# First stage of a hybrid attention layer: squares summed by column groups, own columns loaded later, hi products first; narrow V product and an end in halves

### Which function is being tuned?

```python
def hybrid_layer(x, c, ...):
    shift, scale, gate = split(silu(c) @ w_ada + b_ada, 3)
    h = rms_norm(x, g_pre) * (1 + scale) + shift          # x: 512 x 1024 float32
    fq, fk, fv, ff, fz, nq, kc, vc, ks, vs, kw, vw, ng, nz = split(h @ w_in)
    o_fox = fox_attention(fq, fk, fv, log_sigmoid(ff + b_forget))   # 8 heads of 64, causal
    o_nsa = compressed, selected and window attention (rope on q, k; 2 kv heads), mixed by sigmoid(ng)
    y = concat(o_fox * silu(fz), o_nsa * silu(nz)) @ w_out
    return x + gate * rms_norm(y, g_post)
```

### What does the change do?

The sums of squares use 32 columns of ones in four column groups, one product per chunk, and VectorE no longer adds pairs of chunks. The constants come in two parts, the identity on ScalarE's queue and the rest later on SyncE's; the own tokens' columns are loaded after the first roots, and their sums, roots and modulation are moved to later chunks. The columns of the adaLN sums come from a product with one column of a folded identity in place of a transpose and a reduction. In the first two chunks all hi by hi products come first. The keep-awake products are 12, 2, 2, 2, 3 and 4 in place of 22, 3, 3 and 6. The native V product uses 64 columns of weights at a time. The gate sum, the gate's transposes and the SiLU product move later in the tail, and the output projection is written to two banks of 256 columns each, the last two chunks half by half.

```diff
-                sp.dma_start(xT[:, k0:k1, :], d["xT"][:, k0:k1, :]).then_inc(x_in[i], 16)
-            sp.dma_start(kon[:, :], d["consts"]).then_inc(kon_in, 16)
+                sp.dma_start(xT[:, k0:k1, :], d["xT"][:, k0:k1, 0:SEQ]).then_inc(x_in[i], 16)
...
+                if u == ("w6", 2):
+                    sp.wait_ge(var_done, NT)
+                    sp.dma_start(x_own[:, :, :], d["xT"][:, :, SEQ:XW]).then_inc(xo_in, 16)
                 if u == ("w6", 5):
+                    sp.dma_start(kon[:, P:K_END], d["consts"][:, P:K_END]).then_inc(kon_in, 16)
...
             act.dma_start(vecT[:, :], d["vec_cols"]).then_inc(cols_in, 16)
+            act.dma_start(ident, d["consts"][:, 0:P]).then_inc(ident_in, 16)
...
+            dve.wait_ge(ident_in, 16)
+            link(dve.tensor_reduce(ident32[:, :], ident.rearrange("p (g t) -> p t g", g=4), AX_X, ALU.add))
             dve.wait_ge(cols_in, 16)
...
-                if j == KD // 2 - 1:
-                    dve.tensor_tensor(o, x_odd, x_odd, ALU.mult).then_inc(sq_added, 1)
-                else:
-                    link(dve.tensor_tensor(o, x_odd, x_odd, ALU.mult))
-                    dve.wait_ge(sq_done, j + 1)
-                    dve.tensor_tensor(o, o, sq_even[:, j % 2, :], ALU.add).then_inc(sq_added, 1)
+                dve.tensor_tensor(sq_odd[:, j % 2, :], x_odd, x_odd, ALU.mult).then_inc(odd_done, 1)
...
-                link(dve.tensor_reduce(ada_col[:, :], MISC_BANK[:, 0:2 * P].rearrange("p (i j r) -> p i j r", i=2, j=4)[:, :, :, 0],
-                                       AX_X, ALU.add))
-                dve.tensor_scalar(shift[:, c:c + 1], ada_col[:, 0:1], vecT[:, V_BSHIFT + c:V_BSHIFT + c + 1], None,
+                dve.tensor_scalar(shift[:, c:c + 1], MISC_BANK[:, 0:1], vecT[:, V_BSHIFT + c:V_BSHIFT + c + 1], None,
                                   ALU.add)
...
-                    last = pe.transpose(MISC_BANK[:, i * P:i * P + P], ada_sb[:, i * P:i * P + P], ident)
+                    last = pe.matmul(MISC_BANK[:, i:i + 1], ada_sb[:, i * P:i * P + P], ident32[:, 0:1], start=True, stop=True)
...
-                return pe.matmul(bank[0][:, :], ones[:, :], src, start=first, stop=last_one)
+                for g in range(4):
+                    last = pe.matmul(bank[0][32 * g:32 * g + 32, 0:P], ones[:, 0:32],
+                                     src.rearrange("p (m g t) -> p g m t", m=NT, g=4)[:, g], start=first, stop=last_one)
+                return last
...
+            keep_awake(12)
+            for j in range(KD // 2):
+                pe.wait_ge(even_done, j + 1)
+                square_sums(sq_even[:, j % 2, :], j == 0, False).then_inc(sq_summed, 1)
+                pe.wait_ge(odd_done, j + 1)
+                last = square_sums(sq_odd[:, j % 2, :], False, j == KD // 2 - 1)
+                if j < KD // 2 - 1:
+                    last.then_inc(sq_summed, 1)
+                    keep_awake(2)
+                else:
+                    last.then_inc(var_ready, 1)
+            pe.wait_ge(ident_in, 16)
+            pe.wait_ge(silc_done, 1)
+            ada_half(0, 0)
+            keep_awake(3)
+            ada_half(0, 1).then_inc(ada_ready, 1)
             pe.wait_ge(root_done, 1)
             spread_roots(range(2))
             columns(0)
             spread_roots(range(2, NT)).then_inc(rstd_ready, 1)
-            keep_awake(6)
-            for c in range(KD):
+            keep_awake(4)
+            for c in range(2):
+                pe.wait_ge(hi_done, c + 1)
+                pe.wait_ge(h_hi_done, c + 1)
+                for i in range(6):
+                    if c == 0 and i == 5:
+                        pe.wait_ge(rstd_done, 1)
+                    pe.matmul(bank[i][:, :], w_hi[:, c, i * P:i * P + P], h_hi[:, c, :], start=(c == 0), stop=False)
+                ada(c + 1)
+                s = wait_split(("w6", c))
+                for i in range(6):
+                    pe.matmul(bank[i][:, :], w_lo[:, s, i * P:i * P + P], h_hi[:, c, :], start=False, stop=False)
+                    if i == 3:
+                        columns(c + 1)
+                pe.wait_ge(h_cut, c + 1)
+                for i in range(6):
+                    last = pe.matmul(bank[i][:, :], w_hi[:, s, i * P:i * P + P], h_lo[:, c, :], start=False, stop=False)
+                last.then_inc(split_used, 1)
+            ada(3)
+            for c in range(2, KD):
...
-                        last = pe.matmul(ON_BANK[:, o0:o0 + HD], pT[:, s % 2, kt * P:kt * P + P], vnf[:, kt, v0:v0 + HD],
-                                         start=(kt == 0), stop=(kt == NT - 1))
+                        for a in range(2):
+                            c0 = kt * P + HD * a
+                            last = pe.matmul(ON_BANK[HD * a:HD * a + HD, o0:o0 + HD], pT[:, s % 2, c0:c0 + HD],
+                                             vnf[:, kt, v0:v0 + HD], start=(kt == 0), stop=(kt == NT - 1))
...
-                for h in range(2):
-                    last = pe.matmul(OUT_BANK[HD * h:HD * h + HD, :], yT[:, n, HD * a:HD * a + HD],
-                                     w[:, 512 * h:512 * h + 512], start=(k == 0), stop=(k == KD - 1))
+                for half in halves:
+                    for h in range(2):
+                        c = 512 * h + 256 * half
+                        last = pe.matmul(OUT_BANK[half][HD * h:HD * h + HD, 0:256], yT[:, n, HD * a:HD * a + HD],
+                                         w[:, c:c + 256], start=(k == 0), stop=(k == KD - 1))
...
-            project(6)
-            project(7).then_inc(o_ready, 1)
+            project(6, (0,))
+            project(7, (0,)).then_inc(o_ready, 1)
+            project(6, (1,))
+            project(7, (1,)).then_inc(o_ready, 1)
```

More of the change, by code:

```diff
@@ L168, in core_program @@
         with ExitStack() as early:
[L169 to L172, removed]
+            xT = sb("xT", [P, KD, SEQ], F32, early)
+            rstd = sb("rstd", [P, SEQ], F32, early)
+            rstd_own = sb("rstd_own", [P, OWN], F32, early)
             ada_sb = sb("ada_sb", [P, 2 * P], F32, early)
-            ada_col = sb("ada_col", [P, 2], F32, early)
             var = sb("var", [P, NT + 1], F32, early)
             rstd_col = sb("rstd_col", [P, NT + 1], F32, early)
+            ident32 = sb("ident32", [P, 32], F32, early)
+            with ExitStack() as stats:
+                sq_even = sb("sq_even", [P, 2, SEQ], F32, stats)
+                sq_odd = sb("sq_odd", [P, 2, SEQ], F32, stats)
+            x_own = sb("x_own", [P, KD, OWN], F32, early)
         with ExitStack() as mid:
@@ L200, in core_program @@
         raw_landed = [sem(f"raw_landed{i}") for i in range(NRAW)]
[L201 to L202 removed]
+        cols_in, kon_in, cs_in, small_in, mask_in, rows_in, xres_in, ng_in, xo_in = (sem(n) for n in (
+            "cols_in", "kon_in", "cs_in", "small_in", "mask_in", "rows_in", "xres_in", "ng_in", "xo_in"))
         x_in = [sem(f"x_in{i}") for i in range(len(XPARTS))]
         fills_done, consts_done = sem("fills_done"), sem("consts_done")
[L205 removed]
+        even_done, odd_done, sq_summed, ident_in, osq_own = (sem(n) for n in (
+            "even_done", "odd_done", "sq_summed", "ident_in", "osq_own"))
         var_ready, var_done, root_done, rstd_ready, rstd_done = (sem(n) for n in (
@@ L343, in sine @@
                 pool.tensor_tensor(t_swap[:, i, :], t_swap[:, i, :], cs[:, 1, :], ALU.mult).then_inc(sin_done, 1)
-            low(0)
+            for n in range(5):
+                low(n)
             pool.wait_ge(var_done, NT + 1)
@@ L348, in _ @@
                 .then_inc(root_done, 1)
-            for n in range(1, KD):
+            for n in range(5, KD):
                 low(n)
@@ L382, in own_high @@
             def own_high(c):
-                act.activation(h_own[:, c, :], xT[:, c, SEQ:XW], ACT.Identity, bias=shift[:, c:c + 1])\
+                act.wait_ge(xo_done, c + 1)
+                act.activation(h_own[:, c, :], x_own[:, c, :], ACT.Identity, bias=shift[:, c:c + 1])\
                    .then_inc(own_done, 1)
@@ L388, in _ @@
                     high(c)
-                if c == 1:
-                    act.wait_ge(rstd_ready, 2)
[L391 to L407, removed]
-                else:
-                    own_high(c)
+                act.wait_ge(xm_done, c + 1)
+                act.activation(h_hi[:, c, :], xT[:, c, :], ACT.Identity, bias=shift[:, c:c + 1]).then_inc(h_hi_done, 1)
+                if c == 0:
+                    act.activation(rstd[:, :], RSTD_BANK[:, :], ACT.Copy).then_inc(rstd_done, 1)
+                    high(1)
+                elif c == 3:
+                    act.wait_ge(xo_in, 16)
+                    act.activation(sq_odd[:, 0, :].rearrange("p (k t) -> p k t", k=KD), x_own[:, :, :], ACT.Square)\
+                       .then_inc(osq_own, 1)
+                elif c == 5:
+                    act.wait_ge(rstd_ready, 2)
+                    act.activation(rstd_own[:, :], OWN_RSTD, ACT.Copy).then_inc(rstd_done, 1)
```

(119 more changed lines are left out.)

59 lines of the change are left out of this document (29 added, 30 removed).

### What does the profiler show before the change?

One profiled execution on the slowest core, in us unless ns is written; L12 is line 12 of the kernel. 1 busy time (PEld: TensorE's weight loads), 2 busy tenths in 40 slices (PEclk: granted clock), 3 DMA queues, 4 the chain that ended last, 5 costly groups with the idle time before them and its releaser, 6 DMA issues.

```text
span 175.1 us, 2875 instructions; the slowest of 8 cores (173.7 to 175.1 us)
## 1 busy us (share of the span) xinstructions
PE 164.5 (94%) x1099; PEld 119.4 (68%) x1099; DVE 85.6 (49%) x179; ACT 65.8 (38%) x136; POOL 48.8 (28%) x43
## 2 busy tenths in 40 slices
PE   6988699999999999999999999999999999999980
PEld 6953565677666886578898997778888865455420
DVE  0363514753453469996600064994664378115102
ACT  2140422333332158717030262379645330225210
POOL 3000505444313402899841230232242000000001
PEclk9999999999999999999999999999999999999998
DMA  4999999999999992899584292124842999991001
GB/s 93 262 288 331 341 344 328 340 321 327 289 310 320 336 345 114 209 251 309 203 246 174 95 280 109 57 89 138 312 183 37 339 263 331 346 313 60 0 4 60
DMA packets 13565, 39.80 MB, mean 227 GB/s; under 512 B 2032, under 2 KB 2416, under 8 KB 13552
## 3 DMA queue, kind: packets, MB, share of 16 engines
q1 hardware_dynamic: 13408, 39.57, 70.4%
q10 hardware_dynamic: 144, 0.05, 0.2%
HBM read 39.35 MB, written 0.26 MB: 226 GB/s over the span
## 4 chain that ended last, share of the span: by engine, by line
PE 57%; issue 24%; DVE 7%; DMA 6%; ACT 2%; POOL 1%; SPq 0%; POOLq 0%; DVEq 0%; ACTq 0%
PE bank L888 14%; PE bank L890 12%; PE bank L889 12%; DMA xT<-in_xT 6%; PE bank L1004 4%; PE bank L916 3%; PE bank L1047 2%; PE bank L937 2%; PE bank L1199 1%; PE bank L1182 1%; PE bank L1156 1%; PE bank L926 1%; DVE h_lo L619 1%; ACT h_hi L393 1%; POOL w_lo L337 1%
## 5 line engine op out<-in xcount | busy, mean ns | idle before, releaser
L337 POOL TENSOR_TENSOR w_lo<-raw,w_hi 128x768 fp32r<-128x768 f32 (+2 forms) x24 | 36.9, 1543 | 53.6 <-ACT w_hi L380 53.5
L888 PE MATMUL bank<-h_hi,w_hi 128*128 128x512 f32 x64 | 26.7, 417 | 1.5 <-DVE h_lo L619 1.3
L890 PE MATMUL bank<-h_hi,w_lo 128*128 128x512 f32 x64 | 25.2, 394 | 0.0
L889 PE MATMUL bank<-h_lo,w_hi 128*128 128x512 f32 x64 | 25.1, 393 | 0.0
L888 PE MATMUL bank<-w_hi,h_hi 128*128 128x264 f32 (+1 forms) x64 | 23.0, 359 | 0.0
L889 PE MATMUL bank<-w_lo,h_hi 128*128 128x264 f32 (+1 forms) x64 | 21.6, 337 | 0.0
L890 PE MATMUL bank<-w_hi,h_lo 128*128 128x264 f32 (+1 forms) x64 | 21.5, 336 | 0.0
L380 ACT ACTIVATE w_hi<-raw 128x768 fp32r<-128x768 f32 (+2 forms) x24 | 16.5, 695 | 8.7 <-DMA raw<-in_w 6.1
L888 PEld LDWEIGHTS bank<-h_hi,w_hi 128*128 128x128 f32 x64 | 12.0, 188 | 6.5 <-issue 3.2
L502 ACT ACTIVATE pT<-bank 128x512 f32<-128x512 f32 x12 | 7.2, 596 | 22.8 <-PE bank L1182 22.8
L1004 PE MATMUL bank<-raw,h_own 128*64 128x512 f32 x64 | 15.0, 598 | 0.0
(11 more groups left out here) (195 smaller groups left out, 246.2 us busy)
## 6 DMA issues: line engine op xcount, KB each, us to landing
raw<-in_ada SPq DMA_DIRECT2D x16, 512.0 KB, 13.1
raw<-in_wq SPq DMA_DIRECT2D x8, 512.0 KB, 13.3
raw<-in_gate SPq DMA_DIRECT2D x8, 512.0 KB, 3.8
raw<-in_wz SPq DMA_DIRECT2D x8, 512.0 KB, 7.3
raw<-in_wo SPq DMA_DIRECT2D x8, 512.0 KB, 7.3
raw<-in_w SPq DMA_DIRECT2D x8, 384.0 KB, 12.7
raw<-in_w2nd SPq DMA_DIRECT2D x8, 260.0 KB, 7.2
raw<-in_fv SPq DMA_DIRECT2D x8, 256.0 KB, 4.1
```

The source lines that it names most:

```text
L337: pool.tensor_tensor(w_lo[:, s, 0:w], raw[:, UNIT[u] % NRAW, 0:w], w_hi[:, s, 0:w].bitcast(F32), ALU.subtract).then_inc(split_done, 1)
L888: pe.matmul(dst, l_hi, r_hi, start=start, stop=False)
L889: pe.matmul(dst, l_hi, r_lo, start=False, stop=False)
L890: return pe.matmul(dst, l_lo, r_hi, start=False, stop=stop)
```

### How long did it take before?

| | before |
|---|---|
| median of 3 runs (lowest to highest), us | 176.97 (176.94 to 177.17) |
| profiled execution, us | 177.1 |
| its span on the slowest core, us | 175.1 |
| PE busy, us (share) | 164.5 (94%) |
| DVE, ACT, POOL busy, us | 85.6, 65.8, 48.8 |
| DMA, GB/s over the span | 227 |
| granted TensorE clock, by core | 0.992 to 1.0 |

### What did the forecast say?

TensorE was taken to set the pace from the first product at 22.23 us until the tail. Start 2.8, V product 1.7 and tail 0.4 make 4.9 us, less 0.3 for idling: near 172.4 us, range 170.4 to 175.0.

### What happened to the run time?

Change in run time: -0.38%.

| | before | after |
|---|---|---|
| median of 20 runs, us | 177.11 | 176.65 |
| lowest run, us | 176.84 | 175.74 |
| ratio to before, 95% interval | | 0.9962 (0.9948 to 0.9977) |
| span on the slowest core, profiled execution, us | 175.1 | 174.7 |
| middle and fastest core's span there, us | 174.3, 173.7 | 173.2, 172.3 |

The change makes the kernel 0.4% faster, by 0.46 us in the medians and by 0.7 us by the ratio, where 4.6 us were forecast (172.4 from 176.97); 176.65 us lies above the range of 170.4 to 175.0 us. The ratio leaves out the slow runs, in which the cores of a die show a lower granted clock (two of the 20 after: 178.39 and 197.18 us). The forecast had the direction and not the size.

A forecast was written before the change was run, and what follows sets the result against it.

The forecast's parts named there:

- 0.3 us taken off in the forecast: Before the first product: 0.3 us subtracted from the summed gain for a TensorE that idles more before the start.
- The shift should survive the stage.: First stage: later weights land well ahead of their use, so the start's 2.8 us gain should last through it.
- priced the selector at 0.3 us once: Chain before the first product: the selector product, one column of a folded identity, counted as 0.3 us.
- The start, 2.8 us forecast: First product of the first stage: starts near 19.4 us in place of 22.23, 2.8 us earlier.
- The landing of the adaLN weights: Second half of the first adaLN weights: limits the start, landing near 16.0 us in place of 17.14, about 1.2 us earlier.
- the sums of squares, forecast to end at 12.5 us: Ahead of the first product: sums in four column groups end near 12.5 us in place of 16.0, leaving the landing as limit.
- The chain behind the landing: Landing to first product: products 0.6, copy 0.42, selector 0.3, column operations 0.45, modulation 0.75, rounding 0.72 us; h_lo no longer awaited.
- The strongest way to the other side: TensorE idles between squares, clock falls, 1.5 first-stage chunks run at half speed: over 5 us, 177.8 us; slower given 0.09.
- The native V product, 1.7 us forecast: Native instances: 64 columns of weights take 0.63 us in place of 0.84; eight instances give 1.7 us, all on TensorE.
- The tail, 0.4 us forecast: Tail: closed gaps and the end in halves (about 0.4 us), less some for narrower output products; 0.4 us net.
- The narrow output products were feared: Tail: eight narrower output products, 0.91 us each before the change, give back some of the tail's gain.

The follow-up runs named there:

- three variants with the same start: The changed kernel with one part altered each: transposes back (ratio to before 0.9932), V wide again (1.0012), own sums beside the adaLN products (0.9932); all keep 12 and 2 keep-awake products.

### Why was the prediction right in direction and wrong in size?

The main cause: the first stage, which is bounded by TensorE's own work, became 2.0 to 2.3 us longer (45.1 us to 47.1 to 47.5 us from its first product to the product after it), and that took back most of what the other stretches gained. The largest part, 1.5 us, is the selector, the products with one column of a folded identity that replace the transposes of the adaLN sums: its seven pairs inside the stage take 4.15 us in place of 2.6. Put alone into the kernel before, it takes the same 1.5 us more, lengthens the stage from 45.1 to 46.24 us on every core, and the kernel from 177.4 to 179.3 us. With the transposes put back into the changed kernel the pairs take 2.6 us again, but the stage fell by 0.7 us only, because TensorE then waited for the second and third chunks' h instead. Another 0.4 us comes from the own tokens' products, placed apart. Term by term, the gain forecast and the gain measured on the slowest core: start 2.8 and 1.0 us, first stage 0 and -2.3, V product and tail together 2.1 and 1.8, and 0.3 us taken off in the forecast; in all 4.6 and 0.5 us.

- **"The shift should survive the stage."** This is the step that failed. The prediction counted an earlier start and took the stage's own work as unchanged. The reason that it gave held, since TensorE on the slowest core waited for no weights in the stage; but it priced the selector at 0.3 us once, ahead of the first product (0.61 us there), and not at the seven later places inside the stage. There each pair of columns took TensorE 0.36 us to the next product's start against 0.14 us for the two transposes. Removing a reduction from VectorE helped TensorE at one place only, where a wait for the second chunk's h_lo of 0.24 us went away when the selector stood alone; it was paid seven times on the engine that had no time. The Trainium skill, page "TensorE: Matmul & The Clock Gate", section "LDWEIGHTS (loading the stationary operand)", says that a weight load takes time by its columns; the trace agrees in kind (loads of 64 columns took 0.14 us in the native V products, loads of 128 columns 0.19 us in the selector's, which move one column past them), but not in size, with 190 ns measured where the page's formula gives an estimate of 107. The same page of the Trainium skill, section "Terms", says that the transpose mode on trn2 is four times faster for FP32; here a pair of transposes ran as two instructions with loads of 140 ns, the selector's pair as four with 190 ns, and no run shows a transpose without that mode.
- **The rest of the stage's growth.** Moving the own tokens' sums and their spread one bank earlier, beside the adaLN products, shortened the stage by 0.4 us (to 46.7 us): placed apart, they had cost two more changes between long and short products. With the selector's 1.5 us that is the growth on the least disturbed cores (45.1 to 47.1 us). On the slowest core TensorE also waited 0.54 us for the second chunk's h_hi, where the quickest core waited 0.17 us. Issuing all hi by hi products of the first two chunks first was suspected and is cleared: with the three products of each bank together again, the kernel took 179.50 us and the stage 48.8 us.
- **The start, 2.8 us forecast, 1.0 us on the slowest core (22.23 to 21.21 us).** The landing of the adaLN weights was rightly named as the limit (the sums of squares, forecast to end at 12.5 us, ended at 14.5, still in time), and its forecast (1.2 us earlier) was near what the middle core had: the median of the cores is 16.5 us before and 15.5 after. On the slowest core it moved from 17.1 to 16.7 us only, and the latest first product of any core from 22.23 to 21.42 us. The chain behind the landing was summed too short: 3.4 us forecast, 4.22 us at best, 4.47 on the slowest core, against 4.84 us on six of the eight cores before and 5.14 on the slowest. So it became 0.6 to 0.7 us shorter, less than the 0.75 us of h_lo, which is no longer waited for; the reduction's 0.2 us went into the slower column products and a wait for the spread roots behind them (0.23 us).
- **The slowest core decides.** Over the runs the middle core's span fell by 1.2 us (174.5 to 173.3 us on average) and the slowest core's by 0.8 us (175.35 to 174.55, medians; those of the kernel before are from the runs beside the variants). An earlier start in which nothing waits but for the first transfers hands their spread between the cores on to the end.
- **The clock, feared at over 5 us.** The fall came in the profiled execution, on four of eight cores, and cost 1.25 us on one; in three variants with the same start it cost one core about 1.5 us. With 20 keep-awake products in place of 12 and 4 in place of 2 the clock held and the time stayed at 176.73 us (0.9954 of before, against 0.9962). The strongest way to the other side did not happen, because the clock was back at 1.00 before the first product on every core (on core 5 from 17.5 us, its first product at 21.42 us), so that no chunk of the stage ran at the lower level. Its sum was also off: a chunk and a half of 5.6 us at half speed would cost 8.4 us, not 5.4. The same page of the Trainium skill, section "What's actually happening", says that an idle TensorE runs at 1.2 GHz; the trace agrees, with a granted clock of 0.50 after a stretch in which TensorE was busy for 2.79 of 5 us.
- **The native V product, 1.7 us forecast, 1.2 us measured.** With the wide product put back the native stretch was 0.77 us and the tail 0.41 us longer. The instance is 0.22 us shorter as forecast, but where transposes follow at once, they take 0.58 us in place of 0.44.
- **The tail, 0.4 us forecast, 1.0 us measured**, 0.4 of it from the V product, which went back when V was wide again. The narrow output products were feared and cost nothing (3.67 against 3.65 us for four). That the V product and the tail together come near the forecast (1.8 against 2.1 us) is partly luck: one was priced too high and the other too low.

### What carries over to other kernels?

Before moving work off an engine that has time, price it on the engine that receives it, at every place where it recurs, and in the stage that this engine bounds: here a reduction of 0.2 us on VectorE, waited for at one place, became 0.22 us on TensorE, seven times. When a start is brought forward, sum the stage behind it anew: what was moved into it, each change between long and short products, and what the shorter first part no longer hides. And where the time is that of the slowest of several cores, forecast the latest landing, not the middle one.

### What did the runs show of the hardware?

A float32 product that moves one column is not nearly free: a pair ran as four passes with four weight loads of 0.19 us, and the next product started 0.36 us after the pair, where it started 0.14 us after a pair of 128 by 128 transposes with two loads of 0.14 us. Native V products with 64 columns of weights take 0.61 us an instance in place of 0.84, but the four transposes right behind them take 0.58 us in place of 0.44; with the wide product put back they took 0.44 us again. And the first piece of x landed between 4.65 and 7.26 us after the core's own first instruction on the eight cores of one execution, the second half of the first adaLN weights between 14.97 and 16.74 us. The first product of the stage came between 19.19 and 21.42 us, the latest of them on the core that the clock had also cost 1.25 us.
